# Two extra matmuls behind each step's sums, in six stretches of a two-layer trunk with expert lookup

## The chip, the cores and the metric

One core of a Trainium2 chip runs the whole program in one launch. The metric is the device time of one execution in microseconds (us): 1866.28 us is the median of three runs of the kernel before (1865.41 to 1866.43).

## What is computed

A trunk of two layers takes 256 prompt tokens and 32 sample tokens of 1024 channels. Layer 0 mixes tokens with a gated delta rule and a linear recurrence, layer 1 with differential attention. Behind each mixer stands a lookup of experts: every token picks 16 of 16384 experts per head through two sets of 128 sub-keys, for 8 heads, and adds up their rows. Cut to the part that matters here, the reference does this for a block of tokens `xb`:

```python
s1, i1 = lax.top_k(sc[:, :, 0], PEER_TOPK)
s2, i2 = lax.top_k(sc[:, :, 1], PEER_TOPK)
...
top_s, sel = lax.top_k(cand_s, PEER_TOPK)
idx = jnp.take_along_axis(cand_i, sel, axis=-1)
gate = jax.nn.softmax(top_s, axis=-1)
act = jax.nn.gelu(jnp.einsum('thed,td->the', u_emb[idx], xb).astype(f32))
return jnp.einsum('the,thed->td', (gate * act).astype(xb.dtype), v_emb[idx])
```

All arithmetic is float32. What the two extra matmuls of the change write is read by nobody.

## The kernel before, in words

**Steps.** The tokens are split into 18 units (9 per layer) of 32 tokens; a unit is worked in 32 steps, 576 steps in all. In step m every partition gathers one row of 2048 floats (u and v of an expert, 1 MB for the 128 partitions) from device memory into one of 8 slots of `UV` (L625, GpSimd's queue). VectorE takes the dot of u with the token (L1195), ScalarE puts it through gelu (L697) and makes a small diagonal matrix `DG` with gate times gelu (L700), and TensorE multiplies `DG` by v and sums over the unit's steps (L2026): four matmuls of 32 output rows and 256 columns each, into the left half of PSUM bank 6 or 7, which take turns by unit. Each matmul in f32 is two instructions, so a step is 8 of them in the trace. The last one raises `vsum`. GpSimd issues the gather of a step once `vsum` shows that the sums of the step 8 before it are done (the first 16 steps have fewer slots). VectorE adds a finished unit's bank to the residual (L1187) two steps into the next unit.

**Mixers in between.** The rest of the network runs between the steps on the same engines. `step_plan` gives each piece of it a step number (`PLAN`), and `Steps.upto` runs the steps up to that number first; on TensorE two fewer (`PE_LAG`). So each engine's order is fixed: some steps, a piece, some steps. Pieces of the second half of layer 0 (prompt tokens 128 to 255): the inversion of a triangular matrix (`inv`, L1834, from step 59, ten links, every link waits for VectorE or ScalarE and they for it), its output projection (`out`, L1737, steps 100 to 108), the queries of the lookup (L1671, from step 118). Layer 1 is worked as a third mixer (`mixer1(2)`: first prompt tile and sample tokens) and a fourth (`mixer1(3)`: second prompt tile). Their pieces: `qkv` (L1671, L2129), eight heads (`head`, from steps 198 and 344) with scores (L2143, L2144), transposes of the weights (L2150) and products (L2158); in the third also the sample tokens' attention to a cache (L2182 and L2183 scores, L2190 transposes, L2198 and L2201 products, steps 219 to 235); the output projection (L1732, L1737, from steps 237 and 376), queries (steps 252 to 273 and 396 to 427). In a head VectorE takes the scores' maximum (L1571) and makes the weights (L1580, L1581); ScalarE takes exponentials.

**Weights** come in blocks of 0.5 MB through four slots (SyncE's queue, L422), each freed by the last matmul that reads it. From step 442 on nothing but steps is left.

`ident` is the 128x128 identity and `keysT` the sub-keys, both in SBUF for the whole run. TensorE runs its instructions in the order of the program below.

Of the kernel before, what the change touches and what calls it, by code (L numbers as in the profile page):

```python
# [74 lines left out]
def slot_of(m):  # L75

    return FREE_SLOTS + m % FREE_SLOTS if m < FIRST else m % UVS
# [17 lines left out]
def step_plan():  # L95
    plan = {}

    def put(ps, m, rows):
        for kind, n, k in rows:
            for j in range(n):  # L100
                m += k
                plan[ps, kind, j] = int(m)

    put(0, 4, (("q", 16, 1.2),))
    put(0, 11, (("cv", 5, 1),))
    put(1, 25, (("sq", 1, 0), ("l2", 1, 3), ("qu", 8, 1.5), ("gate", 1, 3), ("lru", 1, 3), ("dec", 1, 3), ("at", 1, 4),
               ("kv", 1, 3), ("inv", 10, 3.1), ("w", 1, 3), ("vn", 1, 2), ("o", 1, 2), ("on", 1, 3), ("mix", 1, 2),
               ("out", 8, 1.25), ("res", 1, 3),
               ("norm3", 1, 4), ("q", 16, 2.05)))
    put(2, 163, (("begin", 1, 0), ("norm2", 1, 3), ("qkv", 24, 1.25), ("head", 10, 2), ("smp", 3, 3), ("pvs", 1, 6), ("pvd", 1, 3), ("on", 1, 0),  # L110
                 ("on1", 2, 1), ("out", 8, 1.25), ("res", 1, 2), ("norm3", 1, 3), ("q", 16, 1.4)))
    for j in range(8):
        plan[2, "pv", j] = plan[(2, "smp", 1) if j < 4 else (2, "pvs", 0)] + j % 4 + 1
    put(3, 291, (("begin", 1, 0), ("norm2", 1, 3), ("qkv", 24, 2), ("head", 10, 2.5), ("on", 1, 4), ("on1", 2, 2), ("out", 8, 1.5),
                 ("res", 1, 3), ("norm3", 1, 4), ("q", 16, 2.1)))
    for ps in (1, 2, 3):
        first = 2 * (5, 9, 14)[ps - 1]
        for half in range(2):
            ready = 16 * (first + half - 2) + PICK_LEAD
            free = 16 * (2 * (4, 8, 13)[ps - 1] + half - 2) + PICK_LEAD + 13  # L120
            assert plan[ps, "q", (8, 15)[half]] < (ready if ps != 2 else 16 * 18 - 32 + PICK_LEAD + 16 * half), (ps, half)
            assert plan[ps, "q", (8, 15)[half]] > free, (ps, half, free)
    return plan


PICK_LEAD = 8
PLAN = step_plan()
LAM_INIT = 0.8 - 0.6 * math.exp(-0.3)


def build(nc, T):
# [6 lines left out]
    with ExitStack() as ctx:  # L138
        def sb(name, shape, dt=F):
            return ctx.enter_context(nc.sbuf_tensor("sb_" + name, shape, dt))  # L140
# [3 lines left out]
        def S(name):  # L144
            if name not in sems:
                sems[name] = ctx.enter_context(nc.semaphore(name))
            return sems[name]
# [24 lines left out]
        keysT = sb("keysT", [128, 2, 2, NKEY])  # L172
        ident = sb("ident", [128, 128])
# [28 lines left out]
        PS = ctx.enter_context(nc.psum_tensor("PS", [128, 8, 512], F))  # L202
# [26 lines left out]
        a = Arena(ARf, 0, ARENA)  # L229
# [18 lines left out]
        a = Arena(ARf, z, ARENA)  # L248
# [17 lines left out]
        a = Arena(ARf, z, ARENA)  # L266
# [18 lines left out]
        b = Arena(hTf, 0, 2304)  # L285
        V1.VU, V1.Dm, V1.DT, V1.E = (b(4, 128) for _ in range(4))
        b = Arena(MXf, 0, 2304)
# [10 lines left out]
        a = Arena(ARf, 0, uv_end)  # L298
# [12 lines left out]
        b = Arena(Hf, 0, 3 * D)  # L311
# [317 lines left out]
        def _(eng):  # L629
# [292 lines left out]
            def pace(mp):  # L922
                return lambda kind, j=0: run.upto(PLAN[mp, kind, j])

# [147 lines left out]
        def _(eng):  # L1072
# [427 lines left out]
            def pace(mp):  # L1500
                return lambda kind, j=0: run.upto(PLAN[mp, kind, j])

# [43 lines left out]
            def mixer1(mp):  # L1546
# [8 lines left out]
                if ps == 0:  # L1555
                    ch.link(v.tensor_tensor(lq[:, 0:2, :], lq[:, 0:2, :], lq[:, 2:4, :], ALU.mult))
                    v.tensor_reduce(la_[:, 0:2], lq[:, 0:2, :], AX.X, ALU.add).then_inc(S("lam_s"), 1)
                    ch.link(v.tensor_scalar(la_[:, 50:51], cols[:, C_CN:C_CN + 1], 1.0 - LAM_INIT, None, ALU.mult))
                    eng.wait_ge(S("lam_e"), 1)
                    ch.link(v.tensor_tensor(la_[:, 4:5], la_[:, 3:4], la_[:, 2:3], ALU.subtract))  # L1560
                    ch.link(v.tensor_scalar(NL, NL, -LAM_INIT, None, ALU.add))
                for j in range(24):
# [75 lines left out]
        def _(eng):  # L1638
            t_ = nc.tensor
            mm = t_.matmul  # L1640
# [56 lines left out]
            for bb in range(24):  # L1697
# [5 lines left out]
                if bb == 3:  # L1703
                    hT_ready(1)
                    eng.wait_ge(S("par"), 16 * 7)
                    for i, lhs in enumerate((lambda k: hT[:, k, 0:128], lambda k: hT[:, k, 160:288], None)):
                        for k in range(KT):
                            if i < 2:
                                r = mm(PS[:, 4, 8 * i:8 * i + 8], lhs(k), WBA[:, k, :], start=(k == 0),
                                       stop=(k == KT - 1))  # L1710
                            else:
                                for h in range(4):
                                    r = mm(PS[32 * h:32 * h + 32, 4, 16:24], hT[:, k, 128:160], WBA[:, k, :],
                                           start=(k == 0), stop=(k == KT - 1))
# [304 lines left out]
            def step(m):  # L2019
                u, c, sl, dg = m // 32, m % 32, slot_of(m), m % UVS  # L2020
                if c == 0 and u >= 2:
                    eng.wait_ge(S("x_peer"), u - 1)
                eng.wait_ge(S("diag"), m + 1)
                for q in range(4):
                    o = D + 256 * q
                    r = mm(PS[32 * q:32 * q + 32, 6 + u % 2, 0:256], DG[:, dg, :], UV[:, sl, o:o + 256], start=(c == 0),  # L2026
                           stop=(c == 31), skip_group_check=True)
                r.then_inc(S("vsum"), 1)

            run = Steps(step)  # L2030

            def queries(mp, upto):
# [46 lines left out]
            def pace(mp):  # L2079
                return lambda kind, j=0: run.upto(max(PLAN[mp, kind, j] - PE_LAG, 0))  # L2080

# [224 lines left out]
```

## Time and profile before

| | |
|---|---|
| median of 3 runs | 1866.28 us |
| profiled execution, span | 1866.0 us |
| TensorE matmuls busy | 1193.6 us (64%), 9100 instructions |
| VectorE busy | 1230.5 us (66%) |
| ScalarE busy | 738.8 us (40%) |
| GpSimd busy | 710.4 us (38%) |
| moved by DMA | 717.10 MB, mean 384 GB/s |
| gathers | 604.02 MB, 78.7% of the DMA engines' time |
| TensorE's mean granted clock | 0.743 of full speed |

The span is that of one execution under the profiler, from its first to its last instruction. The granted clock is a share of 2.4 GHz; the records have two levels, 1.0 (2.4 GHz) and 0.5 (1.2 GHz). The busy time of matmuls is longer at the lower level for the same work.

### The profile page before, as it was taken

Reading aid. Unit: us, or ns where it says so; the run is one execution under the profiler, and the core shown is the slowest. Engines: PE = TensorE matmul, PEld = TensorE weight load, DVE = VectorE, ACT = ScalarE, POOL = GpSimd, SP = SyncE. Lnnn points to the kernel's source line nnn. Section 1 sums busy time; section 2 is a strip of 40 time slices with the busy share of each in tenths; the row PEclk is TensorE's granted clock in tenths of the full one; section 3 lists DMA queues with packets and bytes.
Section 4 is the critical chain, followed back from the end, with each engine's and each line's share of the span. In section 5 each row is a group of like instructions: output and inputs, shape, how many; then the busy total and the mean of one; then the engine's idle time right before and its main releaser. Section 6 shows DMA issues by size and latency. Waiting matters only on the chain.

```text
span 1866.0 us, 24898 instructions
## 1 busy us (share of the span) xinstructions
PE 1193.6 (64%) x9100; PEld 719.2 (39%) x9100; DVE 1230.5 (66%) x3080; ACT 738.8 (40%) x2012; POOL 710.4 (38%) x651
## 2 busy tenths in 40 slices
PE   8999675566666658865877566656666744444443
PEld 7995462343244336632355144534235400000000
DVE  5556378888665584587674665568765667677664
ACT  2433245634333343384333342257343334333322
POOL 2020244444433333343333433334443354544442
PEclk9999895687878659966789578777767855555555
DMA  5746699999999999999899999999999999999996
GB/s 195 246 156 222 269 391 415 408 379 421 419 419 418 420 392 416 417 420 419 346 418 417 413 419 418 418 422 368 418 419 419 406 420 421 421 421 421 421 421 283
DMA packets 115481, 717.10 MB, mean 384 GB/s; under 512 B 13239, under 2 KB 14391, under 8 KB 41118
## 3 DMA queue, kind: packets, MB, share of 16 engines
q0 software_dynamic: 82944, 604.02, 78.7%
q1 hardware_dynamic: 31406, 110.20, 15.7%
q8 instruction: 72, 1.18, 0.3%
q10 hardware_dynamic: 1008, 1.29, 0.2%
q14 instruction: 51, 0.42, 0.1%
HBM read 711.34 MB, written 4.12 MB: 383 GB/s over the span
## 4 chain that ended last, share of the span: by engine, by line
DMA 50%; PE 25%; DVE 15%; ACT 5%; issue 3%; POOL 1%; SPq 0%; ACTq 0%; POOLq 0%; DVEq 0%
DMA sb_AR<-in_uv,sb_idx 48%; PE PS L1671 8%; DVE sb_AR L1195 7%; PE PS L2026 5%; DMA sb_W<-in_w 2%; PE PS L1834 2%; POOL sb_AR L625 1%; PE PS L1737 1%; ACT sb_DG L700 1%; PE PS L1657 1%; DVE sb_X L1187 1%; ACT sb_gl L697 1%; PE PS L1924 1%; ACT L697 1%; PE PS L2198 1%
## 5 line engine op out<-in xcount | busy, mean ns | idle before, releaser
L625 POOL DMA_INDIRECT sb_AR<-in_uv,sb_idx x576 | 679.1, 1179 | 1006.4 <-PE PS L2026 915.0
L1195 DVE CUSTOM_DVE_ANT_0 sb_AR<-sb_AR 128x1024 f32<-128x1024 f32 x576 | 703.8, 1222 | 468.1 <-DMA sb_AR<-in_uv,sb_idx 466.8
L2026 PE MATMUL PS<-sb_AR,sb_DG 128*32 128x256 f32 x4608 | 483.4, 518 | 530.5 <-ACT sb_DG L700 509.4
L697 ACT ACTIVATE sb_gl<-sb_dots 128x1 f32<-128x1 f32 x576 | 116.2, 202 | 880.1 <-DVE sb_dots L1195 878.9
L2026 PEld LDWEIGHTS PS<-sb_AR,sb_DG 128*32 128x32 f32 x4608 | 118.1, 127 | 833.5 <-ACT sb_DG L700 727.6
L1671 PE MATMUL PS<-sb_hT,sb_W 128*128 128x128 f32 (+1 forms) x2048 | 316.3, 317 | 5.9 <-DMA sb_W<-in_w 5.4
L1671 PEld LDWEIGHTS PS<-sb_hT,sb_W 128*128 128x128 f32 x2048 | 296.1, 216 | 45.8 <-issue 24.9
L700 ACT ACTIVATE sb_DG<-sb_GR,sb_gl 128x32 f32<-128x32 f32 x576 | 185.0, 321 | 18.7
L697 ACT ACT_TABLE_LOAD x69 | 88.5, 1283 | 1.1
L677 ACT ACTIVATE sb_AR<-sb_Hn 32x1024 f32<-32x1024 f32 x72 | 75.8, 1053 | 1.5
L1117 DVE FIND_INDEX8 sb_AR<-sb_AR 128x8 uint32<-128x128 f32 (+1 forms) x216 | 69.3, 328 | 0.0
L1113 DVE MAX8 sb_AR<-sb_AR 128x8 f32<-128x128 f32 (+1 forms) x216 | 65.1, 329 | 1.7 <-ACT sb_AR L892 1.4
L1737 PE MATMUL PS<-sb_W,sb_mixT 128*128 128x512 f32 x96 | 54.7, 698 | 7.2 <-DVE sb_mixT L1461 3.2
L1195 DVE DVE_READ_ACCUMULATOR2_ANT sb_dots<- 128x1 f32 x576 | 46.9, 81 | 0.0
L683 ACT ACT_TABLE_LOAD x35 | 44.9, 1283 | 0.6
L2047 PE MATMUL PS<-sb_AR,sb_keysT 128*128 128x128 f32 (+1 forms) x128 | 28.9, 311 | 21.4 <-ACT sb_mixT L935 19.2
L2129 PE MATMUL PS<-sb_W,sb_hT 128*128 128x128 f32 x256 | 37.5, 307 | 0.0
L2129 PEld LDWEIGHTS PS<-sb_W,sb_hT 128*128 128x128 f32 x256 | 34.4, 216 | 7.3 <-issue 3.3
L1187 DVE TENSOR_TENSOR sb_X<-sb_X,PS 32x256 f32<-32x256 f32 x72 | 30.0, 417 | 2.9 <-PE PS L2026 1.8
L2047 PEld LDWEIGHTS PS<-sb_AR,sb_keysT 128*128 128x128 f32 x128 | 22.1, 214 | 24.1 <-ACT sb_AR L955 24.1
L1737 PEld LDWEIGHTS PS<-sb_W,sb_mixT 128*128 128x128 f32 x96 | 18.5, 214 | 32.6 <-issue 22.6
L2150 PE MATMUL PS<-sb_ident,sb_AR 128*128 128x128 f32 x24 | 7.2, 359 | 37.1 <-DVE sb_AR L1581 37.1
(396 smaller groups left out, 1341.7 us busy)
## 6 DMA issues: line engine op xcount, KB each, us to landing
sb_W<-in_w SPq DMA_DIRECT2D x176, 512.0 KB, 8.0
sb_AR<-in_uv,sb_idx POOLq DMA_INDIRECT x576, 16.6
sb_AR<-in_w SPq DMA_DIRECT2D x7, 512.0 KB, 5.2
sb_AR<-in_w SPq DMA_DIRECT2D x1, 2048.0 KB, 11.6
sb_mixT<-in_kc SPq DMA_DIRECT2D x2, 1024.0 KB, 9.3
sb_hT<-in_vc SPq DMA_DIRECT2D x2, 1024.0 KB, 18.0
sb_AR<-in_w SPq DMA_DIRECT2D x1, 1536.0 KB, 8.3
out_o_k<-sb_AR SPq DMA_DIRECT2D x1, 1152.0 KB, 10.5
```

The source lines that it names most:

```text
L625: g.indirect_dma_start(UV[:, sl, :], None, T[f"uv{layer}"], bass.IndirectOffsetOnAxis(ap=idx[:, c:c + 1], axis=0)).then_inc(S(f"uv_in{sl}" ...
L677: i = s.activation(Hrep[32 * r:32 * r + 32, u % 2, :], Hn[32 * q:32 * q + 32, t, :], ACT.Copy)
L697: ch.link(s.activation(gl[:, sl:sl + 1], dots[:, sl:sl + 1], ACT.Gelu_apprx_tanh))
L700: s.activation(DG[:, sl, :], GR[:, g_ % 2, m % 16, :], ACT.Copy, scale=gl[:, sl:sl + 1])\
L1113: ch.add(v.max(val(i)[:, o:o + 8], src(i)))
L1117: ch.add(v.max_index(ind(i)[:, o:o + 8], val(i)[:, o:o + 8], src(i)))
L1195: v.tensor_tensor_reduce(UV[:, sl, 0:D], UV[:, sl, 0:D], Hrep[:, u % 2, :], 1.0, 0.0, ALU.mult, ALU.add, dots[:, k:k + 1]).then_inc(S("dot ...
L1671: r = mm(PS[:, bank, 0:n], blkw(i % WSLOTS, k), hT[:, k, c0:c0 + n], start=(k == 0), stop=(k == KT - 1))
L1737: r = mm(PS[:, 2 * t + half, :], mixT[:, j, COL[t]:COL[t] + 128], W[:, i % WSLOTS, 512 * half:512 * half + 512], start=(n == 0), stop=(n = ...
L2026: r = mm(PS[32 * q:32 * q + 32, 6 + u % 2, 0:256], DG[:, dg, :], UV[:, sl, o:o + 256], start=(c == 0), stop=(c == 31), skip_group_check=True)
L2047: mm(PS[:, 3, 0:nq], keysT[:, mp // 2, j % 2, :], QT[:, j % 4, 0:nq], start=True, stop=True)\
L2129: r = mm(PS[:, j % 4, 0:128], hT[:, k, c0:c0 + 128], blkw(bb % WSLOTS, k), start=(k == 0), stop=(k == KT - 1))
```

## The change

Behind the four matmuls of a step, and behind the increment of `vsum`, TensorE gets two more matmuls, of the identity with 256 columns of the sub-keys, into the right half (columns 256 to 511) of the unit's own PSUM bank, which nothing else uses. They neither start nor stop an accumulation, wait for nothing and raise nothing. They are left out at the last step of a unit (c = 31), and stand only in steps 59 to 99, 108 to 129, 200 to 249, 276 to 283, 344 to 391 and 434 to 441.

```diff
@@ -125,6 +125,7 @@
 PICK_LEAD = 8
 PLAN = step_plan()
+WARM = ((59, 100), (108, 130), (200, 250), (276, 284), (344, 392), (434, 442))
 LAM_INIT = 0.8 - 0.6 * math.exp(-0.3)
@@ -2026,7 +2027,11 @@
                     r = mm(PS[32 * q:32 * q + 32, 6 + u % 2, 0:256], DG[:, dg, :], UV[:, sl, o:o + 256], start=(c == 0),
                            stop=(c == 31), skip_group_check=True)
                 r.then_inc(S("vsum"), 1)
-
+                if c < 31 and any(a <= m < b for a, b in WARM):
+                    for i in range(2):
+                        mm(PS[:, 6 + u % 2, 256:512], ident[:, :], kflat, start=False, stop=False, skip_group_check=True)
+
+            kflat = keysT[:, 0, :, :].rearrange("p a b -> p (a b)")
             run = Steps(step)
```

## Rows read from the trace of the kernel before

**Rows 1.** The page's chain that ended last, share of the span by engine.

```profile
DMA 50%; PE 25%; DVE 15%; ACT 5%; issue 3%; POOL 1%; SPq 0%; ACTq 0%; POOLq 0%; DVEq 0%
```

**Rows 2.** Busy time by stretch: length, engines' busy us (instructions), granted clock, DMA share, GB/s.

```profile
394.00:418.00 24.00, 14.88 (x143) 9.16 (x141) 22.21 (x52) 9.65 (x25) 10.82 (x10) 0.93 0.93 342
500.00:575.00 75.00, 49.53 (x370) 30.32 (x370) 45.49 (x112) 25.06 (x73) 29.57 (x26) 0.80 1.02 419
801.00:836.00 35.00, 22.96 (x173) 14.50 (x177) 31.28 (x95) 30.77 (x75) 15.29 (x14) 0.74 1.01 421
...
885.00:918.00 33.00, 23.87 (x149) 11.84 (x150) 24.26 (x64) 13.24 (x35) 9.11 (x9) 0.69 0.82 319
1237.00:1306.00 69.00, 42.93 (x288) 25.77 (x288) 54.26 (x149) 46.55 (x103) 27.56 (x21) 0.73 0.98 386
1520.00:1840.00 320.00, 136.40 (x1016) 26.28 (x1016) 218.45 (x518) 103.53 (x296) 156.51 (x127) 0.50 1.01 421
```

**Rows 3.** VectorE's waits in 500-575, 802-836, 1246-1310, 360-445 us: total us, times, longest.

```profile
DVE sb_AR L1195 <- DMA sb_AR<-in_uv,sb_idx: 30.7, 23, 2.2
...
DVE sb_AR L1195 <- DMA sb_AR<-in_uv,sb_idx: 1.4, 1, 1.4
...
DVE sb_la L1571 <- PE PS L2144: 8.8, 5, 2.3
...
DVE sb_mixT L1397 <- PE PS L1834: 8.7, 3, 3.7
```

**Rows 4.** Timeline of GpSimd from 905 us: start, length, operation, [idle before].

```profile
913.73 0.94 POOL L625 DMA_INDIRECT sb_AR<-in_uv,sb_idx  x1 [11.50 <-PE PS L2026]
916.65 0.94 POOL L625 DMA_INDIRECT sb_AR<-in_uv,sb_idx  x1 [1.98 <-PE PS L2026]
```

**Rows 5.** Timeline of TensorE, scores of two heads of the fourth mixer.

```profile
1252.53 1.06 PE L2143 MATMUL PS<-sb_AR 128*128 128x256 f32 x2
1253.38 0.64 PE L2144 MATMUL PS<-sb_msk,sb_ident 128*128 128x128 f32 x2
...
1268.49 0.60 PE L2143 MATMUL PS<-sb_AR 128*128 128x256 f32 x2
1268.92 0.38 PE L2144 MATMUL PS<-sb_msk,sb_ident 128*128 128x128 f32 x2
```

**Rows 6.** Timeline of TensorE, three heads and the end of the heads, third mixer.

```profile
806.00 1.94 PE L2026 MATMUL PS<-sb_AR,sb_DG 128*32 128x256 f32 x16
...
813.62 0.39 PE L2144 MATMUL PS<-sb_msk,sb_ident 128*128 128x128 f32 x2
...
816.03 1.07 PE L2026 MATMUL PS<-sb_AR,sb_DG 128*32 128x256 f32 x16
817.03 0.49 PE L2143 MATMUL PS<-sb_AR 128*128 128x128 f32 x2
...
817.80 0.39 PE L2144 MATMUL PS<-sb_msk,sb_ident 128*128 128x128 f32 x2
...
838.91 2.83 PE L2026 MATMUL PS<-sb_AR,sb_DG 128*32 128x256 f32 x24 [0.88 <-issue]
```

**Rows 7.** Timeline of VectorE in the same heads, where it takes the scores up.

```profile
809.98 0.42 DVE L1571 TENSOR_REDUCE sb_la<-PS 128x2 f32<-128x256 f32 x1 [1.66 <-PE PS L2144]
...
814.18 0.40 DVE L1571 TENSOR_REDUCE sb_la<-PS 128x2 f32<-128x256 f32 x1
...
818.83 0.41 DVE L1571 TENSOR_REDUCE sb_la<-PS 128x2 f32<-128x256 f32 x1
```

**Rows 8.** Timeline of TensorE, products of the sample tokens' attention, third mixer.

```profile
885.68 1.91 PE L2198 MATMUL PS<-sb_hT,sb_AR 128*32 128x128 f32 x8 [0.83 <-ACT sb_AR L1039]
...
888.95 1.91 PE L2198 MATMUL PS<-sb_hT,sb_AR 128*32 128x128 f32 x8
...
892.16 1.04 PE L2198 MATMUL PS<-sb_hT,sb_AR 128*32 128x128 f32 x8
...
893.93 1.04 PE L2198 MATMUL PS<-sb_hT,sb_AR 128*32 128x128 f32 x8
```

## The prediction

> **What bounds the kernel now.** I read the chain of work that ended last first. Half of the span is the DMA of the gathered rows, and only a quarter is TensorE [rows 1]. So the time is mostly the number of bytes over the rate at which they move, plus the moments in which the transfers run dry. The busy time by stretch shows both kinds [rows 2]. In 500 to 575 us, and in the tail from 1520 us where only steps are left, 419 to 421 GB/s move, and this is the full rate here. In three places it falls: 342 GB/s over 24 us from 394 us, 319 over 33 us from 885 us, and 386 over 69 us from 1237 us. Against 421 that is 24 x 79/421 = 4.5 us, 33 x 102/421 = 8.0 us and 69 x 35/421 = 5.7 us of lost transfer time, 18.2 us together. Only there can a change of TensorE's work move the end; elsewhere it only moves idle time.
>
> The waits say which stretch is of which kind [rows 3]. In 500 to 575 us VectorE waits 23 times for a gather, 30.7 us in all: the data are late and the engines are ahead. In 802 to 836 us, the heads of the third mixer, it waits once for a gather, and the engines set the pace. The same holds in 1246 to 1310 us, the heads of the fourth mixer, where VectorE waits 8.8 us for TensorE's scores (L2144), and in 360 to 445 us, where it waits 8.7 us for the matrix inversion on TensorE (L1834).
>
> How a late engine turns into lost time is seen at GpSimd: it waits 11.50 us for the sums of a step (L2026) before it may issue the next gather at 913.73 us [rows 4]. Eight slots hold the gathered rows, so gather m+8 is issued only behind the sums of step m. Once all the gathers out have landed, every further us that step's sums come later is a us in which nothing moves.
>
> **The price of the added work.** The two matmuls behind a step have 128x128 weights and 256 columns in f32. The trace has that form in the scores of the fourth mixer (L2143): two instructions, whose successor starts 0.85 us later (1252.53 to 1253.38) at the half clock and 0.43 us later (1268.49 to 1268.92) at the full one [rows 5]. Two of them are 1.70 or 0.86 us; with their start-up I take 0.9 us at 2.4 GHz and 1.8 us at 1.2 GHz. The step itself costs 2.83/3 = 0.94 us at the half clock (three at 838.91) and (817.03 - 816.03)/2 = 0.5 us at the full one [rows 6]. The stretches hold 177 steps; the six with c = 31 get none, so 171 pairs are added, 154 us at the full clock. No semaphore, wait or transfer is added. The sums' own increment stays ahead of the pair, so the slot of the step itself is not freed later; what is late is everything that TensorE runs next.
>
> **Does the clock rise?** With steps alone it stands at 0.50, with PE busy 136 of 320 us [rows 2]. With a pair behind each step, a step at the half clock is 0.94 + 1.8 = 2.7 us, longer than the 320/(1016/8) = 2.5 us between steps in the tail [rows 2], so the engine has no pause until it is faster. In the stretch from 394 us the row shows 0.93 with PE busy 15 of 24 us. I take it that the full clock is granted in most of the stretches, and keep 1.8 us per pair as the other end.
>
> **What lies on the path, stretch by stretch.** Fills are free where TensorE would wait anyway, and cost their whole length where it goes straight from a step to the mixer's next matmul, since it runs in order.
>
> Steps 108 to 129, 276 to 283 and 434 to 441 (28 + 8 + 8, less one): the gathers are late here [rows 2, 3], a step ends well ahead of the next one's data, and 0.9 us per step moves nothing. Cost 0; at the half clock 0 too as long as VectorE still waits 30.7 us for data. What would be late next is the gather's issue, and its queue covers some us.
>
> Steps 200 to 249, the heads. A head on TensorE is: transposes, two steps, then the scores, then idle for VectorE. The scores start as soon as the steps let them (816.03 and 817.03) [rows 6], so the pairs stand in front of the scores. In the head at 816.03 us (full clock) the scores end at 817.80 + 0.39 = 818.19 us and VectorE takes them up at 818.83, so 0.64 us is slack; the pairs add 1.8 us and 1.2 us comes out. In the one before the slack is 814.18 - (813.62 + 0.39) = 0.17 us, and 1.6 us comes out [rows 6, 7]. In the head at 806.00 us (half clock: VectorE waits 1.66 us and takes the scores up at 809.98, so 3.98 us) the same work at the full clock would take 2.16 + 1.8 = 3.96 us: the clock pays for the pairs and no more; with pairs at the half clock it is up to 3.6 us longer. By the sum: steps 200 to 215 bring 16 x 0.9 = 14.4 us. PE is busy 22.96 us in 801 to 836 at a mean clock of 0.74, so some 52% of it, 11.9 us, ran at the half clock and would shrink by 6 us. Net 8.4 us; slack in five heads takes about 2 us. The three steps at 838.91 us (2.83 us, straight ahead of the sample scores) become about 1.5 + 2.7 = 4.2 us: 1.4 more, of which the scores behind them give some 0.8 back. I take 7 us. Bounds: -4 us (all the pairs hidden in idle time) and +25 us (all 16 at 1.8 us and no gain).
>
> From there on one chain leads to 913.73 us. In the sample's products a step and a product take 888.95 - 885.68 = 3.27 us at the half clock and 893.93 - 892.16 = 1.77 us at the full one; 1.77 + 0.9 = 2.67 [rows 8]: two such rounds gain 0.6 us each, two lose 0.9. Together near 0. So 7 us arrive at the sums that release the gather at 913.73 [rows 4], and the 8 us hole grows by as much. In the output projection behind it, each block with its step takes 2.9 us (the gathers that it releases go out at 913.73 and 916.65) and would take 3.8; it releases a gather and a weight block, about 3.7 us of transfers by the tail's 2.5 us per gather, so the transfers still nearly fill it: 0, at most +3.
>
> Steps 344 to 391: the same picture. Steps 344 to 367 bring 23 pairs, 20.7 us; 42.93 us of PE work at a clock of 0.73 ran to 54% at the half clock and would shrink by 11.6 us. Net 9 us, but here some heads have a third step that waits for its own data and the last two heads have pauses, so I take a third on the path: 3 us, between -5 and +12.
>
> Steps 59 to 99: the inversion has one step ahead of each of its links. 0.9 us more each, about 1 us less for the links that ran at the half clock, and VectorE waits on only three of them [rows 3]: +1 us, between -3 and +4. From step 87 on the gathers are late again.
>
> **Sum**: 7 + 3 + 1 = 11 us. The profiled execution has a span of 1866.0 us and the median is 1866.28, so nothing is left to be added around it: 1866.3 + 11 = 1877.3 us.
>
> **The rivals.** (A) *The clock pays.* The pairs run while TensorE waits for VectorE (the pauses behind the scores of every head), and scores, products and inversion run at 2.4 GHz. For it: the mean clock is 0.74 and 0.69 in 801 to 836 and 885 to 918 us [rows 2], so half of the time or more is at the half clock. Price: 6 us in the heads, 2 x 1.5 = 3 us in the products, up to 6 us in the fourth mixer and 3 us in the inversion, 18 us, if every pair were hidden; with half of it, 1857 us. It decides if more than half of the pairs fall into pauses. Against it: the order on TensorE, where the pauses stand behind the scores and not behind the steps [rows 6]. The Trainium skill (TensorE: Matmul & The Clock Gate, HAM oscillation) has this rule: pauses between bursts of matmuls throw the engine back to the half rate, and the cure is to keep it busy. The pages also have the rule against it: matmuls start and complete in program order (PSUM — Partial Sum Buffer, Engine vs sequencer instructions), so filler work delays what stands behind it. The rows above bear out the second for the heads.
>
> (B) *Nothing moves*: what the pairs cost and the clock gives back are equal, within the queue of gathers: 1866 us, give or take 3. For it: the head at 806 us.
>
> (C) *The clock doesn't rise where it counts*, since the engine pauses for other engines in every head and link. Then the pairs cost 1.8 us: 25 us in the heads at the bound, some 8 us net in the fourth mixer, 3 in the inversion, of which I take two thirds: 1890 us.
>
> **Chances.** Forecast 0.60, A 0.17, B 0.13, C 0.10. The range from 1860 to 1892 us leaves out the better part of A and what is beyond C. 0.2%, or 3.7 us, is about what a measurement of this kernel can tell from no change. Faster by more: 0.17 (A). Within: 0.17 (B, and the low end of the forecast). Slower: 0.66.
>
> **What would show it.** The granted clock in 801 to 918 us, from about 0.7 to 0.85 or more, if the pairs do what they say. VectorE's wait for L2144 in the heads of the third mixer, now 1.7 us once, growing to about 1 us per head. The gather behind step 235 issued some 7 us later, and a longer wait at GpSimd there; 500 to 575 us unchanged in rate. The prediction is wrong if VectorE's waits for scores shrink while the pairs sit in TensorE's pauses, or if the heads end later and the transfers in 885 to 918 us don't lose more.

## The result, and the profile after

The changed kernel takes 1892.07 us (median; 1887.07 to 1895.31) against 1866.36 us for the kernel before in the same comparison. The ratio is 1.0132, with a 95% interval from 1.0109 to 1.0154: 24.6 us slower (20.3 to 28.7). The forecast was +11 us. The profiled execution has a span of 1891.5 us.

The page's chain that ended last, by engine; it answers to [rows 1]:

```profile
DMA 46%; PE 31%; DVE 13%; ACT 5%; issue 3%; POOL 1%; SPq 0%; ACTq 0%; POOLq 0%; DVEq 0%
```

TensorE's share has gone from 25% to 31%, and that of the DMA from 50% to 46%. So part of the end is now set by matmuls where it was set by gathered rows.

Busy time by stretch, with the columns of [rows 2]:

```profile
394.00:418.00 24.00, 20.29 (x151) 14.19 (x152) 22.23 (x47) 9.82 (x25) 9.27 (x9) 0.93 0.92 331
500.00:575.00 75.00, 58.94 (x426) 36.16 (x424) 44.50 (x111) 24.76 (x72) 29.29 (x26) 0.98 1.02 419
801.00:836.00 35.00, 24.45 (x166) 15.32 (x167) 25.80 (x83) 26.39 (x61) 12.67 (x10) 0.86 1.00 407
836.00:885.00 49.00, 41.79 (x328) 23.37 (x328) 31.78 (x79) 22.78 (x59) 17.16 (x17) 0.93 0.98 383
885.00:918.00 33.00, 24.00 (x165) 13.22 (x165) 25.08 (x63) 14.83 (x35) 10.87 (x10) 0.95 0.94 345
901.00:934.00 33.00, 27.43 (x165) 13.95 (x164) 23.13 (x63) 12.20 (x31) 7.64 (x7) 0.84 0.71 255
929.55:971.55 42.00, 42.00 (x244) 18.20 (x244) 19.84 (x54) 14.46 (x31) 13.47 (x13) 0.95 0.96 376
1237.00:1306.00 69.00, 46.73 (x269) 29.36 (x268) 41.40 (x104) 38.20 (x86) 21.09 (x18) 0.80 0.95 386
```

The clock rose as the change wants: 0.98 instead of 0.80 in 500 to 575 us, 0.86 instead of 0.74 in the heads, 0.95 instead of 0.69 in 885 to 918 us. The rate in 500 to 575 us is the same 419 GB/s, since the gathers set the pace there. In the heads it falls from 421 to 407.

A stretch at a fixed time does not hold the same work in both kernels, because the changed one is up to 16 us late at this point. The work of 885 to 918 us before, with the hole ahead of the output projection in it, now runs in 901 to 934 us. There the clock is 0.84, and 255 GB/s move instead of 319: 33 x 166/421 = 13.0 us of transfer time are lost, where it was 8.0. The line from 929.55 us starts at the end of the sums of step 235, which release the gather behind the hole. From the same point on, the kernel before moved more:

```profile
913.43:955.43 42.00, 31.29 (x222) 13.76 (x215) 26.75 (x71) 16.46 (x37) 16.63 (x15) 0.86 0.99 398
```

So the projection moves 376 GB/s instead of 398, another 42 x 22/421 = 2.2 us.

VectorE's waits in 500-575, 801-836, 1265-1330 and 360-445 us (us in total, times, longest), against [rows 3]:

```profile
DVE sb_AR L1196 <- DMA sb_AR<-in_uv,sb_idx: 30.2, 21, 2.2
...
DVE sb_la L1572 <- PE PS L2149: 6.8, 4, 3.1
...
DVE sb_la L1572 <- PE PS L2149: 15.2, 6, 3.9
...
DVE sb_mixT L1398 <- PE PS L1835: 11.3, 5, 5.2
```

The wait for data is unchanged (30.7 us before). The waits for TensorE have grown: 6.8 us for scores in the third mixer's heads, where the prediction read 1.7 us once, and 15.2 us in the fourth's, where it was 8.8 (the stretch is moved by the 19 us that the program is late there).

Timeline of GpSimd; the first line is the gather that stands in [rows 4] at 913.73 us:

```profile
929.85 1.72 POOL L626 DMA_INDIRECT sb_AR<-in_uv,sb_idx  x1 [13.46 <-PE PS L2027]
934.17 0.94 POOL L626 DMA_INDIRECT sb_AR<-in_uv,sb_idx  x1 [2.60 <-PE PS L2027]
938.28 1.13 POOL L626 DMA_INDIRECT sb_AR<-in_uv,sb_idx  x1 [3.18 <-PE PS L2027]
```

It goes out 16.1 us later, and GpSimd has waited 13.46 us for it instead of 11.50. The next two follow 4.3 and 4.1 us apart, where it was 2.92 us.

**Where the 25 us are.** The sums of a step are the last of its matmuls on TensorE's timeline, and their ends can be compared step by step. This table holds the time from the sums of one step to those of another, in us. "No pair there" is the range over the runs below (the kernel before among them) that have no pair in that part.

| steps | what runs | before | no pair there | changed |
|---|---|---|---|---|
| 0 to 192 | (inversion, from 59) | 561.1 | 561.1 to 568.4 | 564.2 |
| 192 to 216 | heads, third mixer | 65.1 | 65.1 to 68.4 | 74.7 |
| 216 to 232 | sample tokens | 54.1 | 51.9 to 54.1 | 56.6 |
| 232 to 248 | output projection | 52.4 | 52.0 to 53.8 | 60.4 |
| 248 to 340 | queries, qkv | 281.0 | | 276.8 |
| 340 to 376 | heads, fourth mixer | 106.5 | 102.6 to 106.5 | 113.2 |
| 376 to 575 | rest | 520.4 | | 519.8 |
| 0 to 575 | | 1640.6 | | 1665.8 |

Against the kernel before, 9.6 us are lost in the third mixer's heads, 2.5 in the sample part, 8.0 in the output projection (4.2 of them come back behind it) and 6.7 in the fourth mixer's heads. Each of these is one execution against one, and kernels without pairs in one of these parts differ there by 2 to 4 us; against their whole range the losses are 6.3 to 9.6, 2.5 to 4.7, 6.6 to 8.4 and 6.7 to 10.6 us. What lies ahead of step 0 is not in this count. It took between 208 and 222 us in the profiled executions, though no kernel changes anything in it, so single spans say little; the runs below are judged by the ratio and by these lengths.

### The profile page after: what moved, and what is told of

The parts are those of the page before. It is cut to its first block, busy times and chain, and to the rows that moved or that the text cites. A ratio compares the mean times of both kernels' runs of the same rounds, so it can differ in the third digit from the quotient of the medians.

```text
span 1891.5 us, 26266 instructions
## 1 busy us (share of the span) xinstructions
PE 1317.4 (70%) x9784; PEld 810.8 (43%) x9784; DVE 1229.2 (65%) x3080; ACT 740.1 (39%) x2012; POOL 713.5 (38%) x651
## 4 chain that ended last, share of the span: by engine, by line
DMA 46%; PE 31%; DVE 13%; ACT 5%; issue 3%; POOL 1%; SPq 0%; ACTq 0%; POOLq 0%; DVEq 0%
DMA sb_AR<-in_uv,sb_idx 44%; PE PS L1672 8%; PE PS L2027 7%; DVE sb_AR L1196 6%; PE PS L2032 5%; PE PS L1835 2%; DMA sb_W<-in_w 2%; PE PS L1738 2%; POOL sb_AR L626 1%; ACT sb_DG L701 1%; PE PS L1658 1%; ACT sb_gl L698 1%; PE PS L1925 1%; ACT L698 1%; DVE sb_X L1188 1%
## 5 line engine op out<-in xcount | busy, mean ns | idle before, releaser
L2027 PE MATMUL PS<-sb_AR,sb_DG 128*32 128x256 f32 x4608 | 463.1, 492 | 455.5 <-ACT sb_DG L701 438.6
L2027 PEld LDWEIGHTS PS<-sb_AR,sb_DG 128*32 128x32 f32 x4608 | 111.7, 124 | 735.3 <-ACT sb_DG L701 630.8
L1672 PE MATMUL PS<-sb_hT,sb_W 128*128 128x128 f32 (+1 forms) x2048 | 304.4, 309 | 5.5 <-DMA sb_W<-in_w 5.1
L1672 PEld LDWEIGHTS PS<-sb_hT,sb_W 128*128 128x128 f32 x2048 | 286.2, 210 | 42.0 <-issue 19.2
L2032 PE MATMUL PS<-sb_keysT,sb_ident 128*128 128x256 f32 x684 | 209.4, 432 | 0.0
L701 ACT ACTIVATE sb_DG<-sb_GR,sb_gl 128x32 f32<-128x32 f32 x576 | 185.1, 321 | 18.7
L2032 PEld LDWEIGHTS PS<-sb_keysT,sb_ident 128*128 128x128 f32 x684 | 125.1, 204 | 88.6 <-issue 77.5
L1114 DVE MAX8 sb_AR<-sb_AR 128x8 f32<-128x128 f32 (+1 forms) x216 | 65.1, 329 | 1.8 <-ACT sb_AR L893 1.4
L1738 PE MATMUL PS<-sb_W,sb_mixT 128*128 128x512 f32 x96 | 48.5, 629 | 4.4 <-DMA sb_W<-in_w 2.2
## 6 DMA issues: line engine op xcount, KB each, us to landing
sb_mixT<-in_kc SPq DMA_DIRECT2D x2, 1024.0 KB, 10.1
```

What stands on the lines that cost most here:

```text
L701: s.activation(DG[:, sl, :], GR[:, g_ % 2, m % 16, :], ACT.Copy, scale=gl[:, sl:sl + 1])\
L1114: ch.add(v.max(val(i)[:, o:o + 8], src(i)))
L1672: r = mm(PS[:, bank, 0:n], blkw(i % WSLOTS, k), hT[:, k, c0:c0 + n], start=(k == 0), stop=(k == KT - 1))
L1738: r = mm(PS[:, 2 * t + half, :], mixT[:, j, COL[t]:COL[t] + 128], W[:, i % WSLOTS, 512 * half:512 * half + 512], start=(n == 0), stop=(n = ...
L2032: mm(PS[:, 6 + u % 2, 256:512], ident[:, :], kflat, start=False, stop=False, skip_group_check=True)
```

## The experiments

The theory was the prediction's: TensorE runs in order, so a pair costs its time where a mixer's matmul follows straight on, and nothing where TensorE would wait. Its rivals: the pairs cost by their number; or the clock pays for them.

**Four parts of the change alone.** Only the list of stretches is cut, for example:

```diff
-WARM = ((59, 100), (108, 130), (200, 250), (276, 284), (344, 392), (434, 442))
+WARM = ((200, 219),)
```

> The pairs stand only behind steps 200 to 218, the heads of the third mixer and the start of its sample part. Theory (each pair stands in TensorE's order in front of the mixer's next matmul, so its time less what the clock gives back is on the path): +7 us by the prediction's term, +8 to +9 by the shift of step 216 in the trace of the change. Rival 1 (the clock gives the pairs back): 0 or below. Rival 2 (the delay alone is swallowed by the gathers in flight and only costs together with the later pairs): below +3 us.

The next three have `((219, 235),)`, `((235, 250),)` and `((344, 392),)`.

> Pairs only behind steps 219 to 234, beside the sample tokens' attention. Prediction's term: 0 (two rounds gain, two lose). By the trace of the change, whose steps move from +13 to +15.5 us in there: +2.5. Rival (pairs at the half clock, which alone do not bring TensorE to the full one): +8 us or more.

> Pairs only behind steps 235 to 249, the output projection of the third mixer. Prediction's term: 0, at most +3, because transfers of weights and gathers fill the longer blocks. Rival read from the trace of the change (each of six or seven blocks releases one gather and one weight block 1.2 us later while no other transfer is out): +7. A second rival (it cost only because all the transfers had run dry earlier, behind the late heads): 0 to +3 here, and +20 rather than +13 for the heads and the sample part by themselves.

> Pairs only behind steps 344 to 391, the heads and the output projection of the fourth mixer. Prediction's term: +3. By the shift of the steps in the trace of the change (+19 at step 344, +25.5 at step 392): +6.5. Rival (clock pays): below 0.

| pairs at | ratio (95%) | us | its part by the steps | no pair there |
|---|---|---|---|---|
| heads, third mixer | 1.0055 (1.0033 to 1.0076) | +10.3 | 192 to 216: 73.6 | 65.1 to 68.4 |
| sample tokens | 1.0038 (1.0022 to 1.0054) | +7.1 | 216 to 232: 58.0 | 51.9 to 54.1 |
| output projection | 1.0018 (0.9998 to 1.0037) | +3.4 | 232 to 248: 58.3 | 52.0 to 53.8 |
| fourth mixer | 1.0046 (1.0014 to 1.0078) | +8.6 | 340 to 376: 111.1 | 102.6 to 106.5 |

Three parts cost by themselves, so the delay of the heads is not swallowed when it comes alone; the interval of the output projection reaches from no change to the rival's 7 us. The four add up to 29 us, some 5 more than the whole change, with intervals of 3 to 6 us either way on each. In none of the four is the clock's gain seen to exceed the price of the pairs.

In the sample part a round is the product of one head with the step behind it; two groups have four rounds each. This is the first group, the starts of the four rounds, on TensorE's timeline of the kernel before:

```profile
856.19 1.91 PE L2198 MATMUL PS<-sb_hT,sb_AR 128*32 128x128 f32 x8 [2.01 <-ACT sb_AR L1039]
...
859.45 1.91 PE L2198 MATMUL PS<-sb_hT,sb_AR 128*32 128x128 f32 x8
...
862.12 1.04 PE L2198 MATMUL PS<-sb_hT,sb_AR 128*32 128x128 f32 x8
...
863.89 1.04 PE L2198 MATMUL PS<-sb_hT,sb_AR 128*32 128x128 f32 x8
```

and with the pairs, in sample_only:

```profile
865.55 1.91 PE L2203 MATMUL PS<-sb_hT,sb_AR 128*32 128x128 f32 x8 [0.83 <-ACT sb_AR L1040]
...
870.03 1.06 PE L2203 MATMUL PS<-sb_hT,sb_AR 128*32 128x128 f32 x8
...
872.98 1.06 PE L2203 MATMUL PS<-sb_hT,sb_AR 128*32 128x128 f32 x8
...
875.93 1.06 PE L2203 MATMUL PS<-sb_hT,sb_AR 128*32 128x128 f32 x8
```

The first three rounds took 3.26, 2.67 and 1.77 us and now take 4.48, 2.95 and 2.95. The first still starts at 1.2 GHz, so it pays for its pair and gains nothing; the second gains less than its pair costs; the third, at the full clock in both, shows the price alone: 1.18 us. None of the three gains. (The fourth has no pair, as its step is the last of a unit.) The rival of pairs that stay at the half clock is refuted: from the second round on the products take 1.06 us instead of 1.91.

The prediction had worked out only the second group, with 2.67 us for a round with its pair. In sample_only its rounds start like this:

```profile
897.66 1.06 PE L2203 MATMUL PS<-sb_hT,sb_AR 128*32 128x128 f32 x8 [0.83 <-ACT sb_AR L1040]
...
900.61 1.06 PE L2203 MATMUL PS<-sb_hT,sb_AR 128*32 128x128 f32 x8
```

That is 2.95 us, so the two rounds at the half clock gain 0.3 us each, not 0.6, and the two at the full one lose 1.2 each, not 0.9.

In the output projection, the 42 us from the sums of step 235 on, first of outproj_only, then of a run with no pair there (late_only), show what the prediction missed:

```profile
920.09:962.09 42.00, 41.72 (x251) 18.17 (x252) 20.73 (x58) 14.65 (x31) 13.37 (x14) 1.00 0.96 371
```

```profile
912.54:954.54 42.00, 31.19 (x221) 13.34 (x214) 26.35 (x71) 16.46 (x37) 17.19 (x15) 0.86 0.99 399
```

TensorE is busy nearly all the time, and the transfers fall from 399 to 371 GB/s, which is 42 x 28/421 = 2.8 us of transfer time. A block with its step is now 4.1 us long, and one gather and one weight block, 3.7 us by the prediction's estimate, no longer fill it; seven such blocks with 0.4 us each are 2.8 us as well. The steps lose more for the moment (58.3 us, against 52.0 to 53.8), and part of it comes back: steps 248 to 288 take 114.9 us, against 117.1 to 119.9 in the runs without pairs there.

**The halves of the two terms that were off.** Again only the list is cut, to `((219, 225),)` and to `((344, 368),)`.

> Pairs only behind steps 219 to 224, the first half of the sample tokens' attention. The prediction's sum worked out the second half (225 to 232) and wrote 0 for the whole. Theory (the first half was missed: three of its four rounds already run at the full clock, so each pair costs its 1.1 us, less the 1.5 us of the one round that gains): half of the 5.5 us of both halves or more, +2.5 to +4 us between steps 216 and 232 of the trace. Rival (the second half is mis-sized, the first has nothing to cost): within 1 us of no change there.

> Pairs only behind steps 344 to 367, the heads of the fourth mixer, without the steps and the output projection behind them. Theory (the third on the path that the prediction took was too small, nearly all of the net 9 us of its own working is on the path): +8 us between steps 340 and 376 of the trace, as with pairs up to step 391. Rival (the heads cost the predicted 3 us and the rest comes from the pairs of steps 368 to 391): +3 us there.

sample_first: ratio 1.0030 (1.0009 to 1.0051), +5.6 us; steps 216 to 232 take 57.0 us, against 58.0 with both halves. So some four of the five us come from the half that the sum had left out (against 51.9 to 54.1 us without pairs). fourth_heads: 1.0052 (1.0028 to 1.0076), +9.7 us; steps 340 to 376 take 110.7 us, against 111.1 with the pairs up to step 391. The heads carry that term; the pairs behind them cost nothing that can be seen (steps 376 to 396 take 55.6 us with them and 53.0 to 58.3 without). The timeline of TensorE shows two starts of products, one head apart, in fourth_heads:

```profile
1258.32 0.61 PE L2163 MATMUL PS<-sb_AR 128*128 128x128 f32 x4
...
1267.29 0.61 PE L2163 MATMUL PS<-sb_AR 128*128 128x128 f32 x4
```

and the same head with no pair there, in outproj_only:

```profile
1265.41 0.61 PE L2163 MATMUL PS<-sb_AR 128*128 128x128 f32 x4
...
1267.92 0.64 PE L2027 MATMUL PS<-sb_AR,sb_DG 128*32 128x256 f32 x8 [0.89 <-ACT sb_DG L701]
...
1272.22 0.61 PE L2163 MATMUL PS<-sb_AR 128*128 128x128 f32 x4
```

Both run at the full clock and have three steps: 8.97 us against 6.81. Three pairs (3 x 1.1 us) put 2.2 us onto the path of this head. Only a third of them is hidden, about the 0.89 us for which the third step waited for its data; the prediction had let only a third of its net count.

**Where the forecast was zero or nearly so.** The lists are `((108, 130), (276, 284), (434, 442), (442, 576))` and `((59, 100),)`.

> Pairs only behind steps whose gathers come late: 108 to 129, 276 to 283, 434 to 441, and all 134 steps from 442 to the end, where nothing but steps is left; some 170 pairs, as many as in the change. Theory: hidden behind the gathers, within 3 us of no change, with TensorE's granted clock in the tail well above 0.50. Rival (the pairs cost time of their own, by their number): +25 us as in the change.

> Pairs only behind steps 59 to 99, beside the inversion. Prediction's term: +1 us, between -3 and +4. By the trace of the change (the steps move by +1.6 us at step 56 and by +3 at step 104): +1.5. Rival (every pair on the path at its 1.1 us): +11 us or more.

late_only: 1.0006 (0.9992 to 1.0020), steps 0 to 575 in 1641.8 us. first_only: 1.0004 (0.9989 to 1.0020), steps 56 to 104 in 129.3 us, against 127.3 to 131.3 without pairs. The number of pairs does not decide by itself: 171 cost 25 us in one set of places, and 166 at most 4 in another. The tail in late_only, beside [rows 2]:

```profile
1520.00:1840.00 320.00, 220.13 (x1514) 107.81 (x1511) 218.39 (x514) 103.50 (x295) 185.09 (x125) 0.96 1.01 421
```

The clock went from 0.50 to 0.96, and the rate stayed at 421 GB/s: where the data are late, the clock bought nothing either.

**The price, doubled and halved.** Four matmuls behind steps 200 to 218, and one behind each step of the whole change:

```diff
-                    for i in range(2):
+                    for i in range(4):        # heads_double, with WARM = ((200, 219),)
+                    for i in range(1):        # one_each, with the change's WARM
```

> Steps 200 to 218 of the third mixer with four matmuls behind each in place of two. Theory (a pair on the path costs 1.1 us at the full clock, the clock has nothing more to give): 19 x 1.1 = 21 us more than with two, +27 to +31 us against the kernel before. By the prediction's 0.9 us per pair: 17 us more. Rival (much of a pair is hidden in the heads' pauses): less than 10 us more.

> The change with one matmul behind each step in place of two. Theory (each matmul on the path costs its 0.57 us, and the clock is granted as before): the 50 or so pairs on the path of the two mixers cost some 28 us less and the clock's gain stays: between -3 and +5 us against the kernel before. Rival (one is too little for the full clock): +10 to +20 us, with granted clocks near those of the kernel before.

heads_double: steps 192 to 216 take 88.2 us, 14.6 more than with one pair, and steps 0 to 575 18.7 more. The ratio is 1.0087 (1.0057 to 1.0117), +16.3 us: 6 us over heads_only, with intervals of 6 and 4 us either way on the two. By the steps this is near the 17 us of the prediction's price; by the ratio it is short of the +27 to +31 of my theory and as small as the rival said, and that difference stays open. TensorE's timeline in a head, first of the changed kernel, then of heads_double:

```profile
818.11 0.64 PE L2027 MATMUL PS<-sb_AR,sb_DG 128*32 128x256 f32 x8
818.68 1.13 PE L2032 MATMUL PS<-sb_keysT,sb_ident 128*128 128x256 f32 x4
819.74 0.64 PE L2027 MATMUL PS<-sb_AR,sb_DG 128*32 128x256 f32 x8
820.31 1.13 PE L2032 MATMUL PS<-sb_keysT,sb_ident 128*128 128x256 f32 x4
821.27 0.38 PE L2148 MATMUL PS<-sb_AR 128*128 128x128 f32 x2
...
823.75 0.33 PE L2155 MATMUL PS<-sb_ident,sb_AR 128*128 128x128 f32 x1 [1.42 <-DVE sb_AR L1582]
```

```profile
822.02 0.64 PE L2027 MATMUL PS<-sb_AR,sb_DG 128*32 128x256 f32 x8
822.59 1.99 PE L2032 MATMUL PS<-sb_keysT,sb_ident 128*128 128x256 f32 x8
824.52 0.64 PE L2027 MATMUL PS<-sb_AR,sb_DG 128*32 128x256 f32 x8
```

A step takes 0.5 us alone [rows 6], 1.63 with a pair and 2.50 with two. The second pair costs 0.87 us, as the prediction priced it; the first costs 1.13, and why it costs more is not shown. The 16 second pairs times 0.87 are 13.9 of the 14.6 us, so by these steps nothing of a second pair is hidden. The last line of the changed kernel shows why: TensorE still idles 1.42 us in the head, but behind the scores, where VectorE works, and the pairs stand in front of them.

one_each: 1.0052 (1.0032 to 1.0073), +9.7 us, where I had expected +5 at most. In the heads it costs less than a pair (69.2 us, against 73.6). In the sample part it takes 59.8 us, more than the change itself (56.6). Its timeline there, first products of three rounds in a row:

```profile
859.83 1.91 PE L2203 MATMUL PS<-sb_hT,sb_AR 128*32 128x128 f32 x8 [0.83 <-ACT sb_AR L1040]
...
864.40 1.92 PE L2203 MATMUL PS<-sb_hT,sb_AR 128*32 128x128 f32 x8
...
868.97 1.92 PE L2203 MATMUL PS<-sb_hT,sb_AR 128*32 128x128 f32 x8
```

Two rounds of 4.57 us and the start of a third at 1.2 GHz, where sample_only has one of 4.48. The rival is right for this part: one matmul did not bring the clock there, and cost at the half clock.

**The same pairs in another place.** No pair behind any step; instead one pair per head of both mixers, once where TensorE waits for VectorE, once in front of the scores (the last of the eight, behind which no scores follow, in front of the last transposes):

```diff
                 def p_transposes(h):
+                    if run.m % 32:            # pause_fills; front_fills has these lines ahead of qk(h)
+                        for i in range(2):
+                            mm(PS[:, 6 + run.m // 32 % 2, 256:512], ident[:, :], kflat, start=False, stop=False,
+                               skip_group_check=True)
                     eng.wait_ge(S("pc"), 8 * ps + h + 1)
```

> No pair behind any step; instead one pair per head of the third and fourth mixer (14 to 16 in all) at the place where TensorE waits for VectorE's weights (in front of the wait of the transposes, where the change's trace shows 1.4 us of idle time per head in the third mixer and 1.9 us in the fourth). Theory (the order on TensorE makes the cost, not the extra work): nothing is delayed, and what the clock gives back remains: -3 to -8 us. Rival 1 (extra work costs wherever it stands): +5 us or more. Rival 2 (the clock gives back nothing that counts, the heads wait for VectorE anyway): within 2 us of no change.

> The same 14 to 16 pairs as in the run with pairs in the pauses, moved a few instructions up: behind the steps of a head and in front of its scores, one pair per head. Theory (place decides): each delays the scores by 1.1 us less the slack and what the clock returns: +4 to +10 us, VectorE's waits for the scores longer again. Rival (the amount decides, not the place): the same time as with the pairs in the pauses, -5 us.

> The kernel with one pair per head in the pauses once more, beside the two above. Theory: faster by 0.1 to 0.4%, as measured (0.9972, 0.9957 to 0.9987). Rival (the first measurement was chance: its profile showed no segment clearly shorter): 1.000 within 0.15%.

pause_fills: 0.9972 (0.9957 to 0.9987). The same kernel again: 0.9988 (0.9973 to 1.0003). front_fills: 1.0008 (0.9991 to 1.0024). In the pause the pairs don't cost, and probably gain 2 to 5 us. In front of the scores they don't cost the +4 us or more that I expected: steps 192 to 216 take 66.7 us, like the 66.2 and 65.3 of the pauses. In 340 to 376 it is 106.4 us, against 102.5 and 101.3, but the runs without pairs spread as far there (102.6 to 106.5). So one pair per head in front of the scores is about paid for, by the higher clock (0.98 in 805 to 840 us) and by slack, which these runs don't tell apart; that the place alone is worth some 4 us is suggested by the ratios and not shown. The place theory was too strong for a single pair; with one pair behind every step, so two or three per head, the heads cost 10 us in each of the two mixers.

A head of pause_fills on TensorE shows the pair in the pause:

```profile
816.16 1.03 PE L2155 MATMUL PS<-sb_keysT,sb_ident 128*128 128x256 f32 x4
818.13 0.33 PE L2159 MATMUL PS<-sb_ident,sb_AR 128*128 128x128 f32 x1 [0.94 <-DVE sb_AR L1582]
```

Behind the pair 0.94 us of idle time are left.

**A version that is faster than both.** Pairs in the pauses of both mixers' heads, in the longest ones of the sample part and ahead of the output projections, in front of what ends them, and one matmul in a pause of 1.0 us; `warm(n)` issues n matmuls as above.

```diff
+AHEAD = {219: 4, 225: 4, 227: 2, 228: 2, 234: 2, 344: 4}
...
             def step(m):
+                warm(AHEAD.get(m, 0))
                 eng.wait_ge(S("diag"), m + 1)
...
                 def p_transposes(h):
+                    warm(2)                   # not in gaps_only
...
+                warm(4)
                 eng.wait_ge(S("os_n"), ps + 1)
...
+                warm(1)
                 eng.wait_ge(S("mix1"), (4, 6)[ps])
```

> Pairs only where TensorE stands idle for over 2 us in the traces: in front of the wait of the heads' transposes, in front of the waits of steps 219, 225 and 344 (4.6 to 5.9 us idle: four matmuls), 227, 228 and 234 (2.3 to 2.7 us: two), in front of the wait for the normed heads ahead of both output projections (4.1 to 4.7 us: four) and one matmul ahead of the first block's wait (1.0 us). Theory (pairs in pauses cost nothing and the products and the first output block, some 15 us at 1.2 GHz, run faster): 4 to 7 us below the run with pairs in the heads' pauses, so -8 to -12 us. Rival (gathers in flight and VectorE set the pace there): -5 us, as with the heads alone. Second rival (the pause shrinks and the pair delays what ends it): 0 to +5 us.

> The version with pairs in all the pauses, without those in the heads. Theory 1 (the gain comes from the sample's products and the first output block, where gathers run dry): -5 to -7 us, as with the heads. Theory 2 (half of it comes from the heads): -3 us.

> The version with pairs in all the pauses once more, beside the one without the heads. Theory: 0.9966 again (0.9948 to 0.9985), between 5 and 7 us faster than the kernel before. Rival (chance): 1.000 within 0.15%.

pause_more: 0.9966 (0.9948 to 0.9985), and again 0.9959 (0.9940 to 0.9978): 6 to 8 us faster than the kernel before, less than the 8 to 12 us that I expected, and by the intervals not told from the rival's 5. Steps 0 to 575 take 1633.4 and 1635.7 us, against 1640.6. gaps_only: 0.9986 (0.9964 to 1.0008) and 1639.6 us; by itself that is not told from no change, and how the gain divides between the heads and the rest stays open. TensorE in pause_more, second group of the sample's products, and around the output projection's start:

```profile
891.14 1.06 PE L2207 MATMUL PS<-sb_hT,sb_AR 128*32 128x128 f32 x8 [0.83 <-ACT sb_AR L1040]
...
892.93 1.04 PE L2207 MATMUL PS<-sb_hT,sb_AR 128*32 128x128 f32 x8
...
902.11 1.99 PE L2034 MATMUL PS<-sb_keysT,sb_ident 128*128 128x256 f32 x8
907.36 2.40 PE L2222 MATMUL PS<-sb_ident,sb_Hn 128*128 128x128 f32 x10 [3.26 <-DVE sb_Hn L1623]
...
911.33 1.98 PE L1738 MATMUL PS<-sb_W,sb_mixT 128*128 128x512 f32 x4
```

The first round now takes 1.79 us (3.27 before [rows 8]), and the first block of the output projection runs at the full clock (1.98 us for these matmuls). The transposes at 907.36 stay at 1.2 GHz: 3.26 us of idle time lie between them and the four matmuls ahead.

## Why the prediction was wrong, step by step

The direction was right, and so was the mechanism in outline: the clock rises, and the pairs cost more than it returns. The size was not: 25 us instead of 11, just beyond the upper end of the range. What failed are the price of a pair and the sums for three places behind the first heads.

- **The clock rises**: right. 0.86 in the heads, 0.95 in 885 to 918 us (0.84 over the work that stood there before).
- **A pair costs 0.9 us**: short. 0.87 is what a second pair costs; the one behind a step costs 1.13 to 1.18 (1.63 - 0.5 in the heads, 2.95 - 1.77 in the products). Over the 57 pairs of the two mixers' heads and the sample part the difference of 0.25 us is up to 14 us, an estimate, less what slack and the clock take.
- **Heads of the third mixer, +7 us**: right in mechanism, and the size lies within the interval. Alone 73.6 us against 65.1 to 68.4 without, +10.3 us by the ratio (6.2 to 14.2). (16 pairs at 1.8 us are 28.8 us, not the 25 of the upper bound.)
- **"Together near 0" for the sample's products**: this step failed. It summed the second group of four heads and let it stand for all. In the first group none of three rounds gained (+1.2, +0.3 and +1.2 us), and in the second a round with its pair took 2.95 us, not 2.67. Alone the part costs 5 us by the steps, 7.1 by the ratio (4.1 to 10.1), and its first half some four of the five.
- **Output projection, "0, at most +3"**: the 0 was too low. The blocks came out at 4.1 us instead of the 3.8 forecast, and the transfers did not fill them: 2.8 us by the rate of outproj_only. In the change 8.0 us were lost up to step 248 and 4.2 came back by step 340; alone it costs 3.4 us (-0.4 to 6.9), which does not tell the bound of 3 from the rival's 7.
- **Fourth mixer, +3 us**: the term was mis-sized. The working gave a net 9 us, and I took a third of it, counting on third steps and pauses to hide the rest. Alone the heads cost 9.7 us (5.2 to 14.2); in the steps of the change 6.7. In the head shown, the third step's wait hid one of three pairs.
- **Inversion +1, the three late stretches 0**: right within the intervals. 0.7 us (-2.1 to 3.7) and 1.1 us (-1.5 to 3.7, with the whole tail). The late stretches hold 22 + 8 + 8 steps, not 28 + 8 + 8, which changes nothing at a cost of 0.
- **The signs named in advance**: the clock, the waits for the scores (6.8 us in four) and the unchanged 500 to 575 us came as said. The transfers in 885 to 918 us did not lose more (345 GB/s, 319 before), which the prediction named as a sign against it; but the hole only came later, and over the same work in 901 to 934 us the loss is 13.0 us, where it was 8.0: the hole grew by 5 us, where 7 were forecast. The gather behind step 235 went out 16.1 us later, not 7: 4.4 us had come ahead of the sums of step 200 (kernels without a pair up to there differ by as much), 11.7 came from there on, as the heads and the sample part say.

Rival A, the clock pays, holds where the pairs stand in the pauses (0.9966 and 0.9959 in the best version) and not for the change. Rival C is refuted by the clock, though its 1890 us came close; that was luck. The rule that speaks against the change, matmuls in program order (the Trainium skill, PSUM — Partial Sum Buffer, Engine vs sequencer instructions), is borne out by the head at 818.11 us: 1.42 us of idle time behind the scores hid nothing of the pairs in front of them. The rule for it, that pauses throw TensorE back to the half rate (the Trainium skill, TensorE: Matmul & The Clock Gate, HAM oscillation), is borne out as well, by the version with pairs in the pauses: 1.79 us instead of 3.27 for the same round, and 0.9959 for the whole.

## What to carry to other kernels

In this kernel, work that only warms the clock paid in the pause itself, in front of the wait that ends it, and cost behind an instruction that is followed straight away by work on the path. Cost each place by the distance to the next matmul in order, for every group of the stretch and not for the one that was looked at; and where the working gives a net of 9 us, do not discount it by a cover that no row shows. A higher clock where the data are late was worth nothing: 0.96 instead of 0.50 in the tail, at the same 421 GB/s.

## What the runs showed that was not expected

The first pair behind a step costs 1.13 us and the second 0.87. One matmul behind each step, half the work, cost more in the sample part than two (59.8 against 56.6 us), where the first group's products stayed at 1.2 GHz for two rounds and the start of a third. And the time ahead of the first step differs by 14 us (208 to 222) between profiled executions whose work there is the same.
